# Norm scaling moved behind the products, residuals in quarters, and presets awaited later, in an eight-core decoder layer

## The chip, the cores and the metric

The kernel runs on eight cores of one Trainium2 chip as one program. Each core computes 128 of the 1024 prompt tokens and one of the eight sample rows of 4 tokens, so 132 columns at its end. The time is device microseconds of the slowest core. An execution ends when the last core has ended.

## The reference, cut to what matters

The layer is computed in float32. The part around the change is this, for the core's own tokens:

```
h = h + _rmsnorm(mix @ lw["w_out"], lw["mix_post_g"])
f = _swiglu(_rmsnorm(h, lw["ffn2_pre_g"]), lw["ffn2_wg"], lw["ffn2_wu"], lw["ffn2_wd"])
h = h + 0.5 * _rmsnorm(f, lw["ffn2_post_g"])
gp = jax.nn.sigmoid(_rmsnorm(h, lw["ple_pre_g"]) @ lw["w_ple_gate"])
h = h + _rmsnorm(gp * (pemb @ lw["w_ple_proj"]), lw["ple_post_g"])
```

`_rmsnorm(x, g)` divides x by the root of the mean of its squares over the 1024 channels and multiplies by g. `_swiglu(x, wg, wu, wd)` is `(silu(x @ wg) * (x @ wu)) @ wd` with 2816 hidden channels. Ahead of this stands a recurrent stage (RWKV-7: `S = S * w + sa * b + v * k` per token and head), which the kernel solves in chunks of 64 tokens with triangular systems.

## The kernel before, in words

A core runs through its phases one after the other: the first FFN over all earlier tokens, the input projections, attention for the prompt and the sample, then the recurrent stage (`rwkv_phase`) and the tail (`tail_phase`). Each phase is a block in which every engine has its own list of instructions, in the order written. Engines meet at semaphores only; a wait stops everything that stands behind it on that engine. Channels lie on the 128 partitions, in 8 groups of 128 (`KC`); `W` is 132 columns.

**Recurrent stage.** `RwkvSchedule` lists jobs for nine tiles (tile 0 is the 4 sample tokens, the others 128 prompt tokens each): preparation of tile i+1, solving of tile i and the chain of states of tile i-1 are interleaved, and every engine walks this one list. Tile 0's preparation (`prep_of(0)`: products `wa` for decay and gate, the mix, the `scan`, the exclusive sum `excl`, exponentials `expo`, operands up to `bt`) stands first, and its first solving job is `prodb`. Ahead of the list, POOL zeroes six tiles and VectorE's boundary column (L2370 to L2372). VectorE waits for all seven (`zeroed`), compacts masks and an identity (L2521 to L2527), and writes five copies of that identity into the `step` tiles (L2531, semaphore `preset`). TensorE and ScalarE wait for `preset` before their first job, POOL for `zeroed` and `compacted`. SP loads 512 KB weight units into a ring of 12 (`RING_UNITS`, L2897), one more for each that TensorE has used.

**Tail.** TensorE makes the gated merge (L3004), the output product (L3014), and sums squares with a matrix of ones (`pe_sum`, L2923). The residual (L3138, L3140) scales `f` by the norm's reciprocal `rb` and adds it to `h`, each as one operation on 128x1056. The norm before the second FFN then squares `h` on ScalarE, sums on TensorE, takes the root (L2929) and the reciprocal (L2934), multiplies `h` by gain (`hg`, L3145) and by `rb` (`u`, L3149). The second FFN has 22 passes: two units of gate and up products (L3042) on `u`, silu on ScalarE (L3099), the product `hidden` on VectorE (L3161), and one pass later the down product (L3029) into three PSUM banks. Then come two units of projections (L3053), the norm of the FFN's output (its blocks taken out one by one by ScalarE, L3080 and L2919), the second residual, the next norm, 8 gate units (L3066), a sigmoid (L3110), a product (L3168), the last norm and residual, and one store of `h` (L2993).

Of the kernel before, what the change touches and what calls it, by code (L numbers as in the profile page):

```python
# [2202 lines left out]
def rwkv_phase(nc, env, masks, early, proj, state_in, stream, near_u, gates, ob, wkv_prompt, wkv_sample):  # L2203
# [11 lines left out]
    with Phase(nc) as ctx:  # L2215
# [47 lines left out]
        N_ZEROED, N_COMPACTED = 7, 10  # L2263
# [152 lines left out]
        def _(act):  # L2416
            act.wait_ge(consts_in, 16 * 7)
            act.wait_ge(parity, 2)
            act.wait_ge(preset, 1 + plan.DIAGONAL_LEVELS)
            for job in jobs:  # L2420
                kind, t, a = job
                m = NPAIR * size(t)
# [93 lines left out]
        def _(dve):  # L2516
            dve.wait_ge(consts_in, 16 * 7)
            dve.wait_ge(zeroed, N_ZEROED)
# [9 lines left out]
            dve.wait_ge(compacted, N_COMPACTED)  # L2528
            spread = small_ident[:, :].rearrange("p (a t) -> p a t", a=1).broadcast_to([P, H2, 32])
            for x in [step[:, n, :, :] for n in range(plan.DIAGONAL_LEVELS)] + [step5[:, :, 32:]]:  # L2530
                dve.tensor_copy(x, spread).then_inc(preset, 1)  # L2531
            dve.wait_ge(preset, 1 + plan.DIAGONAL_LEVELS)
# [9 lines left out]
            for job in jobs:  # L2542
                kind, t, a = job
                m, n = NPAIR * size(t), size(t)
# [361 lines left out]
class OwnNorm:  # L2906
# [29 lines left out]
    def spread(self):  # L2936
        return self.rb[:, :].rearrange("p (a t) -> p a t", a=1).broadcast_to([P, KC, W])


def tail_phase(nc, env, stream, oa, ob, h1_dram, gates_in, pemb, gains, y_out):  # L2940
# [3 lines left out]
    with Phase(nc) as ctx:  # L2944
# [6 lines left out]
        h, hg, f, sq, u = (sb(n, [P, KC, W]) for n in ("h", "hg", "f", "sq", "u"))  # L2951
# [3 lines left out]
        emb, half = sb("emb", [P, 2, W]), sb("half", [P, 2, KC])  # L2955

# [9 lines left out]
        h_done, hg_done, u_done, scaled = sem("h_done"), sem("hg_done"), sem("u_done"), sem("scaled")  # L2966
        silu_done, hidden_done = sem("silu_done"), sem("hidden_done")
        ple_sig, ple_done = sem("ple_sig"), sem("ple_done")
        block = ctx.enter_context(nc.Block())

# [26 lines left out]
        def _(pe):  # L2997
# [22 lines left out]
            for c in range(KC):  # L3020
                ffn_pre.pe_sum(pe, c)
# [12 lines left out]
            pe.wait_ge(u_done, 1)  # L3034
            for n in range(NF):

                wait(pe, hidden_done, n - 1)
                for a in range(2):
                    unit = gate_no(n) + a
                    stream.ready(pe, unit)  # L3040
                    for c in range(KC):
                        mm = pe.matmul(ps_w[:, 2 * (n % 2) + a, 0:W], stream.block(unit, c), u[:, c, :],  # L3042
                                       start=c == 0, stop=c == KC - 1)
                    mm.then_inc(used, 1)
                if n > 0:
                    down(n - 1)
            down(NF - 1)
            pe.wait_ge(emb_in, 16)
            for k in range(2):
# [5 lines left out]
                mm.then_inc(used, 1)  # L3055
            for c in range(KC):
                ffn_post.pe_sum(pe, c)
            for c in range(KC):
                ple_pre.pe_sum(pe, c)
            pe.wait_ge(u_done, 2)  # L3060
            for n in range(KC):
                stream.ready(pe, GATE + n)

                wait(pe, ple_sig, n - len(gate_banks) + 1)
# [4 lines left out]
                if n > 1:  # L3069
                    ple_post.pe_sum(pe, n - 2)  # L3070
# [330 lines left out]
```

## Time and profile before

| | us |
|---|---|
| timed runs | 1703.67, 1708.92, 1710.37 (median 1708.92) |
| profiled execution | 1700.09 |
| its span, slowest core (4) | 1698.3 |
| its fastest core (6) | 1679.8 |
| recurrent stage on core 4 | 1103.3 to 1486.6 |
| tail on core 4 | 1486.6 to the end |

The page shows one core, the slowest. TensorE is busy 93% of the span and holds nearly all of it; VectorE is at 39% and ScalarE at 23%. A busy TensorE is not always a fast one: the clock it was granted is 1.0 or 0.5 of full speed, and the page's row for it falls below full from the recurrent stage on. What waits inside the last 600 us is read from the timeline; the rows are in the section below. Times in them count from the start of the span. A row of the timeline gives start, duration, engine, line, operation, operands with shapes, and in brackets the idle time of the engine before it with what ended it. For matmuls in float32 the trace holds two records each, so "x16" is 8 matmuls.

### The profile page before, as it was taken

The page shows a single profiled execution, that of the slowest core. Times are in us where ns is not written, and L with a number is a line of the kernel's source. Part 1 is how long each engine was busy: PE and PEld are TensorE (multiplying, and loading weights), DVE is VectorE, ACT ScalarE, POOL GpSimd, SP SyncE. Part 2 cuts the span into 40 slices and gives each one's busy share as a digit, 9 for nine tenths or more (in the row PEclk, how much of TensorE's full clock was granted, in tenths as well). Part 3 has the DMA queues.
Part 4 walks back from the last instruction along what each step waited for, and adds up shares of the span by engine and source line. Part 5 has one row for each costly group of instructions (what it writes and reads, how often), then busy time and mean ns, then how long its engine had stood idle before and what let it go on. Part 6 is the DMA issues. An engine that isn't in the chain of part 4 may idle for free. (4 is left out here: it accounts for less than half of the span.)

```text
span 1698.3 us, 37529 instructions; the slowest of 8 cores (1679.8 to 1698.3 us)
## 1 busy us (share of the span) xinstructions
PE 1581.6 (93%) x17056; PEld 1458.6 (86%) x17056; DVE 667.0 (39%) x1197; ACT 390.1 (23%) x698; POOL 76.4 (4%) x86
## 2 busy tenths in 40 slices
PE   8999999999999999999999989858888989789996
PEld 6999999999999999987999657547777777689995
DVE  4443534525435345269332344454434343221003
ACT  5211111111111111127210224343232331120012
POOL 0000000000000000000100123021001011000000
PEclk9999999999999999999999989857767677799997
DMA  5211211111112111223224427150111101167980
GB/s 155 75 38 38 75 38 38 50 60 41 38 38 75 38 38 50 71 67 85 79 90 125 106 83 216 46 165 16 40 40 40 40 28 30 44 215 230 291 272 14
DMA packets 60574, 140.92 MB, mean 83 GB/s; under 512 B 14776, under 2 KB 29664, under 8 KB 60128
## 3 DMA queue, kind: packets, MB, share of 16 engines
q1 hardware_dynamic: 57680, 128.57, 25.6%
q0 software_dynamic: 2304, 9.44, 1.8%
q8 instruction: 135, 2.21, 0.6%
q10 hardware_dynamic: 432, 0.52, 0.1%
q14 instruction: 23, 0.19, 0.0%
HBM read 131.85 MB, written 6.64 MB: 82 GB/s over the span
## 5 line engine op out<-in xcount | busy, mean ns | idle before, releaser
L99 PE MATMUL f_psg<-f_u_hi,f_w_hi 128*128 128x344 f32 (+1 forms) x672 | 219.1, 326 | 8.9 <-DVE f_u_lo L891 4.9
L99 PE MATMUL f_psu<-f_u_hi,f_w_hi 128*128 128x344 f32 (+1 forms) x672 | 215.2, 320 | 0.0
L100 PE MATMUL f_psu<-f_u_lo,f_w_hi 128*128 128x344 f32 (+1 forms) x672 | 214.8, 320 | 0.0
L100 PE MATMUL f_psg<-f_u_lo,f_w_hi 128*128 128x344 f32 (+1 forms) x672 | 214.8, 320 | 0.0
L101 PE MATMUL f_psg<-f_u_hi,f_w_lo 128*128 128x344 f32 (+1 forms) x672 | 214.7, 319 | 0.0
L101 PE MATMUL f_psu<-f_u_hi,f_w_lo 128*128 128x344 f32 (+1 forms) x672 | 214.5, 319 | 0.0
L99 PE MATMUL f_psd<-f_hid_hi,f_w_hi 128*128 128x344 f32 (+1 forms) x528 | 171.1, 324 | 2.2 <-DVE f_w_lo L768 1.5
L100 PE MATMUL f_psd<-f_hid_lo,f_w_hi 128*128 128x344 f32 (+1 forms) x528 | 168.7, 320 | 0.0
L101 PE MATMUL f_psd<-f_hid_hi,f_w_lo 128*128 128x344 f32 (+1 forms) x528 | 168.6, 319 | 0.0
L752 ACT ACTIVATE f_w_hi<-f_raw 128x1024 fp32r<-128x1024 f32 x63 | 65.5, 1054 | 372.6 <-PE f_psg L101 143.2
L986 DVE TENSOR_TENSOR c_x<-c_x,f_psd 128x344 f32<-128x344 f32 (+1 forms) x240 | 122.4, 510 | 62.8 <-PE f_psd L101 62.5
L99 PEld LDWEIGHTS f_psg<-f_u_hi,f_w_hi 128*128 128x128 f32 x672 | 126.6, 188 | 18.8 <-DVE f_u_lo L317 6.8
L757 DVE TENSOR_TENSOR f_w_lo<-f_raw,f_w_hi 128x1024 fp32r<-128x1024 f32 x53 | 64.0, 1224 | 161.4 <-ACT f_w_hi L752 161.4
L100 PEld LDWEIGHTS f_psg<-f_u_lo,f_w_hi 128*128 128x128 f32 x672 | 126.6, 188 | 0.6
L99 PEld LDWEIGHTS f_psu<-f_u_hi,f_w_hi 128*128 128x128 f32 x672 | 126.7, 189 | 0.0
L101 PEld LDWEIGHTS f_psg<-f_u_hi,f_w_lo 128*128 128x128 f32 x672 | 126.7, 189 | 0.0
L101 PEld LDWEIGHTS f_psu<-f_u_hi,f_w_lo 128*128 128x128 f32 x672 | 126.7, 189 | 0.0
L100 PEld LDWEIGHTS f_psu<-f_u_lo,f_w_hi 128*128 128x128 f32 x672 | 126.5, 188 | 0.0
L99 PEld LDWEIGHTS f_psd<-f_hid_hi,f_w_hi 128*128 128x128 f32 x528 | 99.3, 188 | 6.7 <-DVE c_x L986 2.2
L100 PEld LDWEIGHTS f_psd<-f_hid_lo,f_w_hi 128*128 128x128 f32 x528 | 99.5, 188 | 0.2
L101 PEld LDWEIGHTS f_psd<-f_hid_hi,f_w_lo 128*128 128x128 f32 x528 | 99.3, 188 | 0.0
L3042 PE MATMUL tl_psw<-tl_u,ws_raw 128*128 128x132 f32 x704 | 84.2, 279 | 2.8 <-DVE tl_u L3149 2.8
(413 smaller groups left out, 2204.0 us busy)
## 6 DMA issues: line engine op xcount, KB each, us to landing
ws_raw<-in_tail_units SPq DMA_DIRECT2D x92, 512.0 KB, 5.5
f_raw<-in_ffn_gu SPq DMA_DIRECT2D x42, 512.0 KB, 4.6
f_raw<-in_ffn_d SPq DMA_DIRECT2D x22, 512.0 KB, 3.7
ws_raw<-in_w_in_units SPq DMA_DIRECT2D x16, 512.0 KB, 10.0
f_raw<-in_w_in_units SPq DMA_DIRECT2D x12, 512.0 KB, 4.1
proj<-c_x SPq DMA_DIRECT2D x9, 516.0 KB, 4.0
c_old<-in_x SPq DMA_DIRECT2D x12, 344.0 KB, 3.3
f1y_raw<-in_w_in_units SPq DMA_DIRECT2D x8, 512.0 KB, 5.0
```

Source lines behind the costliest of these rows:

```text
L99: pe.matmul(out, w_hi, x_hi, start=start, stop=False)
L100: pe.matmul(out, w_hi, x_lo, start=False, stop=False)
L101: return pe.matmul(out, w_lo, x_hi, start=False, stop=stop)
L752: act.activation(w_hi[:, w_slot(s, u), :], raw[:, slot, :], ACT.Copy).then_inc(hi_done, 1)
L757: dve.tensor_tensor(w_lo[:, to, :], raw[:, u % 3, :], w_hi[:, to, :], ALU.subtract).then_inc(lo_done, 1)
L986: dve.tensor_tensor(a, a, ps_d[:, n % 2, 0:live_width(t)], ALU.add).then_inc(added, 1)
L3042: mm = pe.matmul(ps_w[:, 2 * (n % 2) + a, 0:W], stream.block(unit, c), u[:, c, :], start=c == 0, stop=c == KC - 1)
```

## The change

In the recurrent stage:
- TensorE and ScalarE wait for the presets only at the first solving job (`prodb` of tile 0), and VectorE writes them there, behind the operands of tile 0.
- POOL zeroes two tiles first (`e_c` and the boundary column) and the other four in front of the first `excl`; the `step` tile is not zeroed any more. VectorE does not wait for zeroes before it compacts.

In the tail:
- The products of the second FFN and of the last gate use `hg` (h times gain) in place of `u`, and `rb` is multiplied in afterwards, on VectorE: `gated` and `raised` for each FFN pass, and one operation for each gate unit. The tiles `u` and their operations go.
- The residuals run in four quarters of two channel groups (`piece`), each scaled, added and multiplied by the gain; TensorE's first gate and up units and the first gate unit of the last stage are computed as the quarters come. The sums of squares of these two norms stand behind those units.
- The FFN's output is squared by bank on ScalarE and taken out by bank on VectorE; its sums stand between the two halves of the projections.
- The last residual has its gain multiplied in for each unit (`weighted`), runs in quarters, and stores each quarter by itself.

On VectorE, at the start of the recurrent stage (`rw_step` and the tile named after it are the presets, `rw_k` the mix, `rw_cum` the scan), before:

```order
L2525 TENSOR_TENSOR rw_even<-c_masks 128x1
L2527 TENSOR_SCALAR rw_even<-rw_even 128x1
L2531 COPY rw_step<-rw_small_ident 128x256 x4
L2531 COPY rw_step<-rw_small_ident 128x8x32
L2537 SCALAR_TENSOR_TENSOR rw_k<-rw_dif,ri_par,ri_raw_s 128x4 x4
L2562 TENSOR_TENSOR rw_kk<-rw_k,ri_par 128x16
L2566 SCALAR_TENSOR_TENSOR rw_cum<-ri_starts,rw_sg 128x16
```

The same presets after the change, between the last operands of tile 0 and the first result of a solving product:

```order
L2615 TENSOR_TENSOR rw_a_in<-rw_kk,rw_a_in 128x16
L2619 SCALAR_TENSOR_TENSOR rw_at<-rw_kk,rw_ex 128x16
L2633 TENSOR_TENSOR rw_bonus<-rw_ps,rw_v 128x16
L2625 TENSOR_TENSOR rw_bt<-rw_a_in,rw_cum 128x16
L2543 COPY rw_step<-rw_small_ident 128x256 x4
L2543 COPY rw_step<-rw_small_ident 128x8x32
L2665 TENSOR_TENSOR rw_xt<-rw_ps,rw_small_masks 4x4x4 x2
```

The five copies have moved behind the whole preparation of tile 0, sixteen instructions down.

On TensorE, from the output product to the first FFN passes (`tl_psn` rows are sums of squares, `tl_psw` gate and up products, `tl_psf` with `tl_hidden` down products), before:

```order
L3014 MATMUL tl_psf<-tl_mix,ws_raw 128x132 x8
L2923 MATMUL tl_psn<-tl_sq,c_ones 128x132 x10
L3042 MATMUL tl_psw<-tl_u,ws_raw 128x132 x32
L3029 MATMUL tl_psf<-tl_hidden,ws_raw 128x132 x8
L3042 MATMUL tl_psw<-tl_u,ws_raw 128x132 x16
```

The same place after the change:

```order
L3040 MATMUL tl_psf<-tl_mix,ws_raw 128x132 x8
L2938 MATMUL tl_psn<-tl_sq,c_ones 128x132 x2
L3065 MATMUL tl_psw<-tl_hg,ws_raw 128x132 x16
L2938 MATMUL tl_psn<-tl_sq,c_ones 128x132 x8
L3080 MATMUL tl_psw<-tl_hg,ws_raw 128x132 x16
L3053 MATMUL tl_psf<-tl_hidden,ws_raw 128x132 x8
```

Eight of the ten sums now stand behind the first pair of units, and the products read `tl_hg`.

On TensorE, behind the FFN (`tl_emb` rows are projections, `tl_psn` sums of squares, the others gate units), before:

```order
L3029 MATMUL tl_psf<-tl_hidden,ws_raw 128x132 x16
L3053 MATMUL tl_psw<-tl_emb,ws_raw 128x132 x16
L2923 MATMUL tl_psn<-tl_sq,c_ones 128x132 x16
L3066 MATMUL tl_psw<-tl_u,ws_raw 128x132 x8
L3066 MATMUL tl_psf<-tl_u,ws_raw 128x132 x16
```

And after:

```order
L3053 MATMUL tl_psf<-tl_hidden,ws_raw 128x132 x16
L3091 MATMUL tl_psw<-tl_emb,ws_raw 128x132 x8
L3098 MATMUL tl_psn<-tl_sq,c_ones 128x132 x8
L3091 MATMUL tl_psw<-tl_emb,ws_raw 128x132 x8
L3108 MATMUL tl_psw<-tl_hg,ws_raw 128x132 x8
L2938 MATMUL tl_psn<-tl_sq,c_ones 128x132 x8
L3108 MATMUL tl_psf<-tl_hg,ws_raw 128x132 x16
```

The sixteen sums are split in two eights, one between the projections and one behind the first gate unit.

The diff, cut to its core:

```diff
+        TILE_PREP = set(job[0] for t in range(TILES) for job in plan.prep_of(t))
+        def first_solving(jobs):
+            return next(job for job in jobs if job[0] not in TILE_PREP and job[0] != "own_gate")
...
         def _(pool):
+            pool.memset(e_c[:, :, :], 0.0).then_inc(zeroed, 1)
             pool.memset(early.raw[:, 0, :, 0:1], 0.0).then_inc(zeroed, 1)
-            for x in (xt[:, :, :, :], s[:, 0, :], e_c[:, :, :], xf[:, :, :, :], step5[:, :, :], step[:, :, :, :]):
-                pool.memset(x, 0.0).then_inc(zeroed, 1)
-            pool.wait_ge(zeroed, N_ZEROED)
-            pool.wait_ge(compacted, N_COMPACTED)
+            pool.wait_ge(zeroed, 2)
             for job in jobs:
                 kind, t, a = job
+                if job == ("excl", 0, 0):
+                    for x in (xt[:, :, :, :], s[:, 0, :], step5[:, :, :], xf[:, :, :, :]):
+                        pool.memset(x, 0.0).then_inc(zeroed, 1)
+                if job == ("seed", 0, 0):
+                    pool.wait_ge(zeroed, N_ZEROED)
+                    pool.wait_ge(compacted, N_COMPACTED)
...
         def _(act):
             act.wait_ge(consts_in, 16 * 7)
-            act.wait_ge(parity, 2)
-            act.wait_ge(preset, 1 + plan.DIAGONAL_LEVELS)
             for job in jobs:
+                if job == first_solving(jobs):
+                    act.wait_ge(parity, 2)
+                    act.wait_ge(preset, 1 + plan.DIAGONAL_LEVELS)
...
         def _(dve):
             dve.wait_ge(consts_in, 16 * 7)
-            dve.wait_ge(zeroed, N_ZEROED)
...
             for job in jobs:
+                if job == first_solving(jobs):
+                    preset_steps()
...
         def _(pe):
             pe.wait_ge(consts_in, 16 * 7)
-            pe.wait_ge(preset, 1 + plan.DIAGONAL_LEVELS)
             for job in plan.pe_jobs:
+                if job == first_solving(plan.pe_jobs):
+                    pe.wait_ge(preset, 1 + plan.DIAGONAL_LEVELS)
...
-            sp.wait_ge(h_done, 3)
-            sp.dma_start(y_out, h[:, :, :]).then_inc(env.y_stored, 16)
-            sp.wait_ge(env.y_stored, 16)
+            for p in range(PIECES):
+                sp.wait_ge(h_done, 2 * PIECES + p + 1)
+                sp.dma_start(y_out[:, piece(p), :], h[:, piece(p), :]).then_inc(env.y_stored, 16)
+            sp.wait_ge(env.y_stored, 16 * PIECES)
...
-            for c in range(KC):
-                ffn_pre.pe_sum(pe, c)
...
-            pe.wait_ge(u_done, 1)
+            def first_gate_and_up():
+                stream.ready(pe, gate_no(0))
+                stream.ready(pe, gate_no(0) + 1)
+                for p in range(PIECES):
+                    pe.wait_ge(hg_done, p + 1)
+                    for a in range(2):
+                        for c in range(piece(p).start, piece(p).stop):
+                            mm = pe.matmul(ps_w[:, a, 0:W], stream.block(gate_no(0) + a, c), hg[:, c, :],
+                                           start=c == 0, stop=c == KC - 1)
+                        if p == PIECES - 1:
+                            mm.then_inc(used, 1)
+            first_gate_and_up()
+            for c in range(KC):
+                ffn_pre.pe_sum(pe, c)
...
+            projected(0)
             for c in range(KC):
-                ffn_post.pe_sum(pe, c)
-            for c in range(KC):
-                ple_pre.pe_sum(pe, c)
-            pe.wait_ge(u_done, 2)
+                pe.wait_ge(bank_squared, c // PER_BANK + 1)
+                mm = pe.matmul(ffn_post.bank, env.ones[:, :], sq[:, c, :], start=c == 0, stop=c == KC - 1)
+            mm.then_inc(ffn_post.summed, 1)
+            projected(1)
             for n in range(KC):
...
+                    if n == 0:
+                        pe.wait_ge(hg_done, PIECES + c // (KC // PIECES) + 1)
...
+                if n == 0:
+                    for c in range(KC):
+                        ple_pre.pe_sum(pe, c)
...
-            for c in range(KC):
-                sum_out(ffn_post, c, place(ps_f, c), half[:, 0, :])
+            for b in range(3):
+                cs = in_bank(b)
+                act.activation(sq[:, cs, :], ps_f[:, b, 0:(cs.stop - cs.start) * W]
+                               .rearrange("p (c t) -> p c t", t=W), ACT.Square).then_inc(bank_squared, 1)
...
-                dve.tensor_tensor(f[:, :, :], f[:, :, :], norm.spread(), ALU.mult).then_inc(scaled, 1)
-                dve.wait_ge(scaled, n)
-                dve.tensor_tensor(h[:, :, :], h[:, :, :], f[:, :, :], ALU.add).then_inc(h_done, 1)
+                for p in range(PIECES):
+                    cs, m = piece(p), (n - 1) * PIECES + p + 1
+                    dve.tensor_tensor(f[:, cs, :], f[:, cs, :], norm.spread_over(KC // PIECES), ALU.mult)\
+                        .then_inc(scaled, 1)
+                    dve.wait_ge(scaled, m)
+                    dve.tensor_tensor(h[:, cs, :], h[:, cs, :], f[:, cs, :], ALU.add).then_inc(h_done, 1)
+                    dve.wait_ge(h_done, m)
+                    dve.tensor_tensor(hg[:, cs, :], h[:, cs, :], by_channel(g, cs), ALU.mult).then_inc(hg_done, 1)
...
             for n in range(NF):
+                dve.wait_ge(used, gate_no(n) + 1)
+                wait(dve, silu_done, n - 1)
+                dve.tensor_tensor(gated[:, n % 2, :], ps_w[:, 2 * (n % 2), 0:W], ffn_pre.rb[:, :], ALU.mult)\
+                    .then_inc(gate_out, 1)
                 dve.wait_ge(used, gate_no(n) + 2)
+                dve.tensor_tensor(raised[:, n % 2, :], ps_w[:, 2 * (n % 2) + 1, 0:W], ffn_pre.rb[:, :], ALU.mult)\
+                    .then_inc(up_out, 1)
...
+            def ple_gate(n):
+                dve.wait_ge(used, GATE + n + 1)
+                dve.tensor_tensor(mix[:, n, :], gate_banks[n % len(gate_banks)], ple_pre.rb[:, :], ALU.mult)\
+                    .then_inc(ple_out, 1)
```

## Rows read from the trace of the kernel before

**Rows 1.** The page's first line: span and the range over the cores.

```profile
span 1698.3 us, 37529 instructions; the slowest of 8 cores (1679.8 to 1698.3 us)
```

**Rows 2.** Busy time by stretch: PE, PEld, DVE, ACT, POOL; granted clock; DMA share, GB/s.

```profile
1103.20:1110.10 6.90, 0.00 (x0) 0.00 (x0) 3.35 (x18) 0.00 (x0) 3.36 (x8) 0.50 0.84 212
...
1525.30:1529.20 3.90, 3.84 (x16) 3.53 (x16) 0.85 (x1) 1.34 (x8) 0.00 (x0) 0.50 0.00 0
...
1531.90:1652.40 120.50, 120.49 (x1058) 120.50 (x1059) 6.45 (x22) 6.16 (x22) 0.00 (x0) 0.99 0.89 279
```

**Rows 3.** Timeline, start of the recurrent stage, several engines.

```profile
1103.30 0.52 POOL L2372 MEMSET rw_xt<- 128x512 f32 x1
...
1106.49 0.31 DVE L2521 COPY rw_small_masks<-c_masks 32x160 f32<-32x160 f32 x1 [4.06 <-POOL rw_step L2372]
...
1108.92 1.09 DVE L2531 COPY rw_step<-rw_small_ident 128x256 f32<-128x256 f32 x5
1110.05 0.62 DVE L2537 SCALAR_TENSOR_TENSOR rw_k<-rw_dif,ri_par,ri_raw_s 128x4 f32<-128x4 f32 x4
...
1110.16 1.87 PE L2732 MATMUL rw_ps<-ri_lw,ri_lora 64*128 64x4 f32 x16 [8.12 <-DVE rw_step L2531]
...
1112.82 0.19 DVE L2566 TENSOR_TENSOR_SCAN rw_cum<-ri_starts,rw_sg 128x16 f32<-128x16 f32 x1 [1.94 <-ACT rw_a_in L2478]
...
1117.06 0.35 PE L2775 MATMUL rw_ps<-rw_at,rw_bt 64*4 64x4 f32 x16 [0.44 <-DVE rw_bt L2611]
```

**Rows 4.** Timeline, from the first norm's reciprocal to the first down product.

```profile
1521.30 0.98 DVE L2934 RECIPROCAL tl_n_rb<-tl_n_sd 128x132 f32<-128x132 f32 x1 [17.28 <-ACT tl_n_sd L2929]
...
1524.89 1.73 ACT L2919 ACTIVATE tl_sq<-tl_h 128x132 f32<-128x132 f32 x8 [3.73 <-DVE tl_h L3140]
...
1525.26 3.89 PE L2923 MATMUL tl_psn<-tl_sq,c_ones 128*128 128x132 f32 x16 [5.23 <-ACT tl_sq L2919]
...
1531.91 8.89 PE L3042 MATMUL tl_psw<-tl_u,ws_raw 128*128 128x132 f32 x64 [2.76 <-DVE tl_u L3149]
...
1540.64 1.96 PE L3029 MATMUL tl_psf<-tl_hidden,ws_raw 128*128 128x132 f32 x16
```

**Rows 5.** Timeline, from the FFN's end to the first gate unit.

```profile
1652.44 0.37 ACT L3080 ACTIVATE tl_f<-tl_psf,tl_half 128x132 f32<-128x132 f32 x1 [5.12 <-PE tl_psf L3029]
...
1657.84 0.37 ACT L2929 ACTIVATE tl_n_sd<-tl_psn,c_eps 128x132 f32<-128x132 f32 x1 [0.54 <-PE tl_psn L2923]
...
1668.92 3.89 PE L3066 MATMUL tl_psw<-tl_u,ws_raw 128*128 128x132 f32 x16 [2.77 <-DVE tl_u L3149]
```

**Rows 6.** DMA issues, FFN loop: count, KB each, median us to landing.

```profile
ws_raw<-in_tail_units SPq DMA_DIRECT2D x64, 512.0 KB, 5.7
```

**Rows 7.** Timeline, from the last gate unit to the store.

```profile
1685.61 1.96 PE L3066 MATMUL tl_psf<-tl_u,ws_raw 128*128 128x132 f32 x16
...
1690.34 0.98 DVE L2934 RECIPROCAL tl_n_rb<-tl_n_sd 128x132 f32<-128x132 f32 x1 [0.42 <-ACT tl_n_sd L2929]
...
1692.65 1.26 DVE L3140 TENSOR_TENSOR tl_h<-tl_h,tl_f 128x1056 f32<-128x1056 f32 x1
1693.93 0.34 SPq L2993 DMA_DIRECT2D out_y<-tl_h  x1
```

**Rows 8.** Timeline, VectorE: two dependent operations and an independent one.

```profile
1172.07 0.42 DVE L2694 TENSOR_TENSOR rw_s_sum<-rw_s,rw_ps 128x256 f32<-128x256 f32 x1 [2.08 <-PE rw_ps L2879]
1172.52 0.43 DVE L2697 TENSOR_TENSOR rw_s<-rw_s_sum,rw_e_c 128x256 f32<-128x256 f32 x1
1172.86 0.68 DVE L2611 TENSOR_TENSOR rw_bt<-rw_a_in,rw_cum 128x512 f32<-128x512 f32 x1
```

**Rows 9.** Groups by line, tail: busy us, mean ns; idle before, releaser.

```profile
L3161 DVE TENSOR_TENSOR tl_hidden<-tl_silu,tl_psw 128x132 f32<-128x132 f32 x22 | 6.4, 293 | 110.8 <-PE tl_psw L3042 110.8
```

**Rows 10.** DMA issues, the last store and a load of 128 KB.

```profile
out_y<-tl_h SPq DMA_DIRECT2D x1, 528.0 KB, 2.9
...
rw_s<-in_state SPq DMA_DIRECT2D x1, 128.0 KB, 2.3
```

More of the change, by code:

```diff
@@ L3041, in _, with projected @@
                     for c in range(KC):
-                        mm = pe.matmul(ps_w[:, 2 * (n % 2) + a, 0:W], stream.block(unit, c), u[:, c, :],
+                        mm = pe.matmul(ps_w[:, 2 * (n % 2) + a, 0:W], stream.block(unit, c), hg[:, c, :],
                                        start=c == 0, stop=c == KC - 1)
                     mm.then_inc(used, 1)
-                if n > 0:
-                    down(n - 1)
+                down(n - 1)
             down(NF - 1)
             pe.wait_ge(emb_in, 16)
-            for k in range(2):
+            def projected(k):
                 stream.ready(pe, PROJ + k)
@@ L3083, in squares_of_h @@
             def squares_of_h(norm, n):
-                act.wait_ge(h_done, n)
                 for c in range(KC):
+                    act.wait_ge(h_done, (n - 1) * PIECES + c // (KC // PIECES) + 1)
                     norm.act_square(act, h[:, c, :], c)
             act.wait_ge(halved, 2)
-            for c in range(KC):
+            for c in range(KC - 1):
                 act.wait_ge(used, OUT + c + 1)
                 sum_out(mix_post, c, single[c % len(single)], gains["mix_post_g"])
+            last = single[(KC - 1) % len(single)]
+            act.wait_ge(used, OUT + KC)
+            mix_post.act_square(act, last, KC - 1)
+            act.activation(f[:, KC - 1, :], last, ACT.Copy, scale=gains["mix_post_g"][:, KC - 1:KC]).then_inc(f_out, 1)
             mix_post.act_root(act)
@@ L3160, in _ @@
                     dve.wait_ge(used, down_no(n - 2) + 1)
-                dve.tensor_tensor(hidden[:, n % 2, :], silu[:, n % 2, :], ps_w[:, 2 * (n % 2) + 1, 0:W], ALU.mult)\
+                dve.tensor_tensor(hidden[:, n % 2, :], silu[:, n % 2, :], raised[:, n % 2, :], ALU.mult)\
                     .then_inc(hidden_done, 1)
-            dve.wait_ge(f_out, 2 * KC)
-            residual(ffn_post, 2)
-            normed(ple_pre, 2, gains["ple_pre_g"])
+            dve.wait_ge(used, PROJ)
+            for b in range(3):
+                cs = in_bank(b)
+                dve.wait_ge(bank_squared, b + 1)
+                dve.tensor_tensor(f[:, cs, :], ps_f[:, b, 0:(cs.stop - cs.start) * W]
+                                  .rearrange("p (c t) -> p c t", t=W), by_channel(half[:, 0, :], cs), ALU.mult)\
+                    .then_inc(f_out, 1)
+            dve.wait_ge(f_out, KC + 3)
+            residual(ffn_post, 2, gains["ple_pre_g"])
+            ple_pre.dve_inverse(dve)
+            dve.wait_ge(ple_pre.ready, 1)
+            def ple_gate(n):
+                dve.wait_ge(used, GATE + n + 1)
+                dve.tensor_tensor(mix[:, n, :], gate_banks[n % len(gate_banks)], ple_pre.rb[:, :], ALU.mult)\
+                    .then_inc(ple_out, 1)
+            ple_gate(0)
             for n in range(KC):
@@ L3168, in _ @@
                 dve.tensor_tensor(f[:, n, :], mix[:, n, :], place(ps_w, n), ALU.mult).then_inc(ple_done, 1)
-            dve.wait_ge(ple_done, KC)
-            dve.wait_ge(ple_post.squared, KC)
-            dve.tensor_tensor(f[:, :, :], f[:, :, :], by_channel(half[:, 1, :]), ALU.mult).then_inc(weighed, 1)
-            dve.wait_ge(weighed, 1)
-            residual(ple_post, 3)
+                dve.scalar_tensor_tensor(out=weighted[:, n, :], in0=mix[:, n, :], scalar=half[:, 1, n:n + 1],
+                                         in1=place(ps_w, n), op0=ALU.mult, op1=ALU.mult).then_inc(ple_weighted, 1)
+                if n + 1 < KC:
+                    ple_gate(n + 1)
+            dve.wait_ge(ple_weighted, KC)
+            ple_post.dve_inverse(dve)
+            dve.wait_ge(ple_post.ready, 1)
+            for p in range(PIECES):
+                cs = piece(p)
+                dve.tensor_tensor(weighted[:, cs, :], weighted[:, cs, :], ple_post.spread_over(KC // PIECES), ALU.mult)\
+                    .then_inc(y_scaled, 1)
+                dve.wait_ge(y_scaled, p + 1)
+                dve.tensor_tensor(h[:, cs, :], h[:, cs, :], weighted[:, cs, :], ALU.add).then_inc(h_done, 1)
 class Env:
```

71 lines of the change are left out of this document (38 added, 33 removed).

## Prediction

> **What bounds the kernel now.** I first read the spans. The time is that of the slowest of eight cores, and the cores differ by 18.5 us for the same amount of work [rows 1]. So a few microseconds can come or go by which core is last. Then I read the busy time by stage. In the second FFN TensorE is busy 120.49 of 120.50 us at a clock of 0.99, while DMA takes 0.89 of its share: there TensorE is the bound, and the change takes no matmul away [rows 2]. What it can take away lies where TensorE stands still or runs at the lower of its two clocks (1.2 instead of 2.4 GHz). There are four such places: the start of the recurrent stage (TensorE 0.00 us busy of 6.90), the norm between the third residual and the second FFN, the two norms between that FFN and the last gate products, and the store at the end. The timeline of each gives the terms.
>
> **Start of the recurrent stage.** Now POOL's memsets begin at 1103.30. VectorE waits for them until 1106.49, compacts masks for 2.43 us, and writes the presets for 1.13 us (1108.92 to 1110.05). TensorE's first product, which reads none of these, starts at 1110.16, because one wait for the presets stands ahead of all its jobs. The scan at 1112.82 then waits 1.94 us for ScalarE's gates, and the first solving product starts at 1117.06, as soon as VectorE's last operand is there [rows 3].
> After the change TensorE's first products and ScalarE's gates run beside VectorE's compaction. VectorE: stage start 1103.3, compaction 2.43, then the mix (0.62) and the product behind it (0.2), so the scan stands at about 1106.5 with its gates ready. From scan to solving product took 4.24 us (1117.06 - 1112.82), and the presets are now in front of that product: 1.13 more. That gives 1111.9, **5.2 us earlier**. The presets are moved and not saved, because TensorE still waits for them where it would otherwise go on.
> POOL's four remaining memsets stand ahead of the first exclusive sum. All six took 3.2 us before, so they end by 1107.1 at the latest, about when the scan ends; ScalarE needs that sum only after a function load and two exponentials. I cost them at nothing. Bounds: 3.2 us if only the memset wait goes, 8.1 us if all of TensorE's idle time before its first product goes.
>
> **Norm before the second FFN.** The reciprocal starts at 1521.30, TensorE sums squares in 3.89 us at half clock, starts the first gate product at 1531.91, and reaches the first down product at 1540.64: 19.34 us [rows 4]. The row of the sums holds 16 records for 8 matmuls, so a matmul costs 0.486 us at half clock. At full clock the down group of 8 takes 1.8 us (1.96 with its pipeline), so 0.225 each.
> In the new order VectorE does scale, add and gain on a quarter at a time. A 128x264 operation is not in the trace; 128x256 takes 0.42 us, a dependent one starts 0.45 after the one before, an independent one 0.34 [rows 8]. A quarter thus costs 0.45 + 0.45 + 0.34 = 1.24 us, and the first is ready 1.33 after the reciprocal's 1.01. Products start at 1523.6, the last quarter is ready at 1527.4, its four matmuls end at 1528.3, the eight sums at 1530.1, and the second pair of units (3.6) at 1533.7, where the first down product can go. The root, the reciprocal and the chain to the first hidden block (together 2.4 us behind the sums) are ready by 1532.5 and lie beside that second pair. So 7.0 us are gained at full clock.
> TensorE will not be at full clock throughout. After the idle stretch its sums ran at 0.50 [rows 2], and in the new order 3.6 us of the 5.23 us that it stood idle before them [rows 4] still stand ahead of the first quarter. All 16 products and 8 sums at half clock cost 7.8 + 3.9 instead of being hidden behind VectorE, which leaves 1.7; with the second pair at half clock too (3.6 more) the term falls to -1.9. But from the second quarter on, TensorE at half clock has work without a gap (1.94 us of matmuls per 1.24 us), which is how it came back to full clock behind 1531.91. I take **5.5 us**, nearer to the full-clock end.
> The Trainium skill, "VectorE: DVE Perf Modes", section "The DRAIN you can't avoid", has the next operation start only once the pipeline of the one before is empty, which speaks against pieces. The rows show an independent operation starting 0.08 us before the end of its predecessor [rows 8]. By the rule a quarter would cost 1.35 us and each chain of quarters would be 0.3 us longer; by the rows it is 1.24.
>
> **FFN loop.** Each of the 22 passes gets two VectorE operations more, about 0.29 us each [rows 9]. VectorE is idle for 5 us of a 5.4 us pass, and behind the up product stand two of them in a row, 0.68 us with hand-over, in front of a down product that TensorE reaches 3.6 us later. Cost nothing. The weight loads land 5.7 us after issue, steady over the loop, while the ring holds 12 units of 1.8 us, so they have some 16 us to spare [rows 6].
>
> **Norms behind the FFN.** ScalarE starts at 1652.44 (call it E); the root of the first norm starts at E + 5.40 [rows 5], because 16 ScalarE operations on single blocks stand before it. Now three squares by bank (the same 1056 columns that took 1.73 us as eight [rows 4]) run beside half the projections (1.8), then the eight sums take 1.8: root at E + 3.6, gain 1.8. The other half of the projections and VectorE's three evacuations lie beside the root. From root to the first gate product took 11.08 us, and from there to the end of the last gate product (1687.57 [rows 7]) 18.65, 29.73 in all. New: root and hand-over 0.47, reciprocal 1.01, first quarter 1.33, three more 3.72, two matmuls 0.5, together 7.0; eight sums 1.8; seven more gate units of 1.8 and five sums between them 1.1: 22.5. Gain 7.2, together with the root's 1.8 it is 9.0 at full clock. In this stretch a quarter feeds TensorE only two matmuls (0.45 us of 1.24), so I expect some time at half clock around the first unit and its sums: sums at half clock would cost 2.1 more, the next unit 1.8 more. I take 1.2 off: **7.8 us**; bounds 3.0 and 9.0.
>
> **End.** One scaling (0.33) comes in front of the last sigmoid. Four quarters of two operations take 3.2 us where two whole ones took 2.57 [rows 7]. The last store is 132 KB instead of 528 KB: a 128 KB load landed in 2.3 us, the whole store in 2.9 [rows 10]. Loss 0.33 + 0.7 - 0.6 = **0.4 us**; bounds -0.2 and 1.0.
>
> **Sum.** 5.2 + 5.5 + 7.8 - 0.4 = 18.1 us. Against the profiled execution (1700.09 us, its span 1698.3 and 1.8 around it) that is 1682.0. That execution lies 0.5% under the median of the timed runs, 1708.92, so I take the sum from the median: **1690.8 us**.
>
> **Rivals.**
> 1. *The clock stays low through both stretches of quarters*, because TensorE gets its work in small bursts between gaps. For it: sums at 0.50 behind every idle stretch [rows 2], first gate unit 3.89 us instead of 1.8 [rows 5]. Against it: the idle stretch ahead of the second place is only about 1 us long (E + 5.4 to E + 6.4), and at half clock the first place leaves no gaps. The terms become 5.2 + 1.7 + 3.0 - 0.7 = 9.2: 1699.7 us. The Trainium skill, "TensorE: Matmul & The Clock Gate", section "HAM oscillation — how this bites in real kernels", describes this re-throttling between bursts; by that rule alone this would be the result. Rows 2 agree with it for a stretch without any work; for bursts no row here shows it.
> 2. *The earlier start is lost again in the recurrent stage*, whose chain runs between both clocks for 380 us. For it: the cores' spread. Against it: no wait there is on anything at a fixed time; the weights were asked for at the stage's start and are used 40 us later. 18.1 - 5.2 = 12.9: 1696 us.
> 3. *Slower: the longer hidden chain reaches TensorE.* Place: the 21 passes with a down product behind a gate and up pair. It begins when raising and multiplying take more than the 3.6 us of the next pair; each 0.1 us past it costs 2.1 us, and from 4.9 us on it outweighs the 18.1 and a further 8.5. Rows give 0.68, so the operations would have to be seven times as slow, through two engines reading PSUM at once. At 5 us: 1720 us.
> 4. *The drawing of the slowest core hides the gain*: timed runs of one program lie 6.7 us apart. About 1702.
>
> **How the numbers follow.** This kernel's measurement cannot tell changes under 0.5% (8.5 us) from none. Chances: forecast 0.62, rival 1 0.16 (half of it under 0.5%), rival 2 0.12, rival 3 0.04, rival 4 0.06. Faster: 0.62 + 0.08 + 0.12 = 0.82, less 0.01 for the forecast's own edge; same: 0.08 + 0.06 + 0.01 = 0.15; slower 0.04. The bounds of the terms add to 3.3 us (3.2 - 1.9 + 3.0 - 1.0) and 24.3 us (8.1 + 7.0 + 9.0 + 0.2). All of them at one end is unlikely, so I take a gain of 8 to 23 us off 1708.9 and add 2 to 5 us for the spread of the runs (1703.67 to 1710.37): 1681 to 1703 us.
>
> **What would show it.** The first product of the recurrent stage within 1 us of its start, the first solving product 8.6 us behind it instead of 13.8. TensorE's first gate product 2.3 us behind the first norm's reciprocal, the down product 13 to 15 us behind it instead of 19.3. From the last down product to the end of the last gate product 27 us instead of 35. The FFN's passes still 5.4 us. I am wrong if the passes grow, if the lower clock covers both stretches of quarters, or if the recurrent stage from its first solving product to its end has grown by as much as its start has shrunk.

## The result and the profile after

The changed kernel took 1689.74 us (median of four runs, 1684.47 to 1693.31), the kernel before beside it 1708.87 us: ratio 0.9894, 95% interval 0.9863 to 0.9925, that is 19.1 us less. Forecast were 1690.8 us and 18.1 us less. The rows below account for 14.6 us, so a part of this agreement is chance.

The first line of the page, and the stretch ahead of the recurrent stage on core 0 and on core 2 (columns as in [rows 2]):

```profile
span 1691.4 us, 37622 instructions; the slowest of 8 cores (1671.7 to 1691.4 us)
...
950.00:1100.00 150.00, 132.20 (x1030) 89.00 (x1030) 64.14 (x119) 57.09 (x108) 30.29 (x42) 0.94 0.42 112
...
950.00:1120.00 170.00, 154.93 (x1026) 102.30 (x1028) 63.38 (x119) 57.43 (x108) 30.34 (x42) 0.78 0.36 99
```

The profiled execution (1693.31 us) is only 6.8 us shorter than that of before. Core 2 does the same attention as core 0 at a granted clock of 0.78 instead of 0.94 (an average over both levels, 1.2 and 2.4 GHz) and enters the recurrent stage at 1119.6 us; six of the eight cores enter it between 1098 and 1104. Nothing is changed there. The mean over the eight cores is what the rows can be held against: it fell by 11.3 us (1690.7 to 1679.3), made up of a start of the stage 3.3 us later, a stage 2.7 us shorter (377.95 to 375.21) and a tail, from the first merge product to the end, 11.9 us shorter (211.13 to 199.23). The table has the terms of the forecast, each read on all eight cores from the same rows as shown below for one.

| mean of eight cores | before | after | gain | forecast |
|---|---|---|---|---|
| stage start to first solving product | 13.82 | 11.38 | 2.4 | 5.2 |
| first norm's reciprocal to first down product | 19.42 | 13.96 | 5.5 | 5.5 |
| last down product to end of last gate product | 34.23 | 27.88 | 6.4 | 7.8 |
| from there to the end | 10.51 | 10.37 | 0.1 | -0.4 |

**Start of the recurrent stage**, timeline of core 2, answering to [rows 3]:

```profile
1119.56 0.12 POOL L2374 MEMSET rw_e_c<- 128x32 f32 x1 [44.88 <-POOLq L82]
...
1119.59 0.31 DVE L2531 COPY rw_small_masks<-c_masks 32x160 f32<-32x160 f32 x1 [0.86 <-PEq L82]
...
1119.60 1.88 PE L2747 MATMUL rw_ps<-ri_lw,ri_lora 64*128 64x4 f32 x16 [1.26 <-PEq L82]
...
1121.25 0.98 POOL L2381 MEMSET rw_xf<- 128x1024 f32 x1
...
1121.61 0.66 DVE L2532 COPY rw_small_ident<-c_ident 32x32 f32<-32x32 f32 x1
...
1123.00 0.61 DVE L2549 SCALAR_TENSOR_TENSOR rw_k<-rw_dif,ri_par,ri_raw_s 128x4 f32<-128x4 f32 x4
...
1123.74 0.18 DVE L2580 TENSOR_TENSOR_SCAN rw_cum<-ri_starts,rw_sg 128x16 f32<-128x16 f32 x1
...
1128.01 2.85 DVE L2543 COPY rw_step<-rw_small_ident 128x256 f32<-128x256 f32 x5
...
1128.78 1.93 POOL L2393 TENSOR_TENSOR rw_dif<-ri_raw 128x1024 f32<-128x1024 f32 x1
...
1130.92 0.35 PE L2790 MATMUL rw_ps<-rw_at,rw_bt 64*4 64x4 f32 x16 [3.12 <-DVE rw_step L2543]
```

TensorE's first product does stand at the stage's start, and the scan no longer waits for gates. But the compaction takes 3.4 us (2.43 before) and the presets, 1.09 us before, take 2.85, and GpSimd's subtraction of tile 1 lies inside them. The same presets by line (count, then minimum, median and maximum of one in ns), and the small identity copies of the compaction, which took 0.16 us each before:

```profile
L2543 DVE COPY rw_step<-rw_small_ident x5: 289/303/1976, 1128.0 to 1128.9; 128x256 f32<-128x256 f32 x5
...
L2532 DVE COPY rw_small_ident<-c_ident x4: 158/405/658, 1119.8 to 1121.6; 32x32 f32<-32x32 f32 x4
```

One copy of the five takes 1.98 us, as long as the subtraction (1.93). Of the identity copies two are slow, 0.58 and 0.66, each beside a memset, and a third takes 0.23; the 32x160 mask copies between them keep their 0.31. The Trainium skill, "SBUF — State Buffer", section "Who interferes with whom", says that a VectorE copy in its two-port mode and a GpSimd operation share one pair of ports, and that whichever comes first keeps it for its whole instruction. The trace agrees: each of the three slow copies ends 0.03 to 0.15 us behind the end of the GpSimd operation beside it.

**Norm before the second FFN**, core 2, answering to [rows 4]:

```profile
1526.28 0.98 DVE L2949 RECIPROCAL tl_n_rb<-tl_n_sd 128x132 f32<-128x132 f32 x1 [17.28 <-ACT tl_n_sd L2944]
...
1528.81 6.32 PE L3065 MATMUL tl_psw<-tl_hg,ws_raw 128*128 128x132 f32 x32 [4.06 <-DVE tl_hg L3194]
1534.96 1.96 PE L2938 MATMUL tl_psn<-tl_sq,c_ones 128*128 128x132 f32 x16
...
1540.36 1.85 PE L3053 MATMUL tl_psf<-tl_hidden,ws_raw 128*128 128x132 f32 x15
```

Products begin 2.53 us behind the reciprocal, the sums that took 3.89 us at half clock take 1.96, and the down product comes at 14.08 us instead of 19.34 (core 4).

**Norms behind the FFN**, core 2, answering to [rows 5], and then the same place on core 3:

```profile
1652.16 1.18 ACT L3152 ACTIVATE tl_sq<-tl_psf 128x396 f32<-128x396 f32 x3 [4.76 <-PE tl_psf L3053]
...
1655.77 0.37 ACT L2944 ACTIVATE tl_n_sd<-tl_psn,c_eps 128x132 f32<-128x132 f32 x1 [1.12 <-PE tl_psn L3098]
...
1658.76 0.69 PE L3108 MATMUL tl_psw<-tl_hg,ws_raw 128*128 128x132 f32 x4 [1.24 <-DVE tl_hg L3194]
...
1659.95 1.06 PE L3108 MATMUL tl_psw<-tl_hg,ws_raw 128*128 128x132 f32 x4 [0.50 <-DVE tl_hg L3194]
...
1663.55 3.66 PE L2938 MATMUL tl_psn<-tl_sq,c_ones 128*128 128x132 f32 x16
```

```profile
1658.13 0.69 PE L3108 MATMUL tl_psw<-tl_hg,ws_raw 128*128 128x132 f32 x4 [1.24 <-DVE tl_hg L3194]
...
1659.32 0.72 PE L3108 MATMUL tl_psw<-tl_hg,ws_raw 128*128 128x132 f32 x4 [0.50 <-DVE tl_hg L3194]
...
1662.43 1.96 PE L2938 MATMUL tl_psn<-tl_sq,c_ones 128*128 128x132 f32 x16
```

Both cores have the same gaps ahead of the first two bursts (1.24 and 0.50 us) and the same first burst, yet on core 2 the clock falls within the second burst (1.06 us instead of 0.72), and it sums at half clock where core 3 does at full. From the last down product to the end of the last gate product it is 29.0 us on cores 0, 1, 2 and 5, and 26.8 on the other four.

**End**, core 2, answering to [rows 7]: the last sum on VectorE, and the four stores as one row.

```profile
1686.16 2.77 SPq L3019 DMA_DIRECT2D out_y<-tl_h  x4
...
1688.14 0.43 DVE L3249 TENSOR_TENSOR tl_h<-tl_h,tl_weighted 128x264 f32<-128x264 f32 x1
```

From that sum's end to the end of the span it is 2.9 us, as on the other cores; before it was 4.4 on core 4 and 4.1 on the other seven. From the first to the last down product it takes 111.76 us in both kernels, so the longer hidden chain reaches no down product.

In some of the executions traced for the experiments, pairs of cores or all eight are granted a clock of 0.81 in the FFN instead of 1.00 (below, cores 2 and 0 of experiment 1, whose tail is that of before), and their tails are 24 to 28 us longer, so rows of the tail are read on cores at 1.00.

```profile
1530.00:1640.00 110.00, 110.00 (x810) 110.00 (x810) 4.97 (x17) 5.05 (x18) 0.00 (x0) 0.81 0.77 238
...
1530.00:1630.00 100.00, 100.00 (x891) 100.00 (x890) 5.55 (x19) 5.04 (x18) 0.00 (x0) 1.00 0.87 289
```

### The profile page after: what moved, and what is told of

Same layout as the page of the kernel before. It is cut to its first block and busy times, and to the rows that moved or that the text cites. A ratio compares the mean times of both kernels' runs of the same rounds, so it can differ in the third digit from the quotient of the medians.

```text
span 1691.4 us, 37622 instructions; the slowest of 8 cores (1671.7 to 1691.4 us)
## 1 busy us (share of the span) xinstructions
PE 1590.8 (94%) x17056; PEld 1461.2 (86%) x17056; DVE 686.0 (41%) x1281; ACT 389.7 (23%) x685; POOL 75.6 (4%) x85
## 5 line engine op out<-in xcount | busy, mean ns | idle before, releaser
L2730 PE MATMUL rw_ps<-c_near_u,ws_raw 128*128 128x132 f32 x256 | 78.6, 397 | 4.8 <-ACT c_gates L2473 4.8
```

What stands on the lines that cost most here:

```text
L2730: mm = pe.matmul(bank[:, 0:W], stream.block(t, a), near_u[:, a, :], start=a == 0, stop=a == KC - 1)
```

## Experiments

The time is that of the slowest core, and its median moves with the core that is drawn. So for experiments 1, 2, 9 and 10 I give two other numbers beside it, over all cores of all timed executions of a kernel: the median span of a core, and the mean over the shorter half. Where the two differ shows how far they can be trusted, some 3 us. Times are compared with the kernel before on the same chip; experiments 1 to 4, 5 to 8, and 9 and 10 ran on one chip each. Experiments 3 to 8 were timed one to three times each and are read by their rows alone.

**1. The start alone.** The kernel before with the diff's part on `rwkv_phase`.

> The kernel before with the change to the recurrent stage alone. Theory (from the rows of the changed kernel: first solving product 11.35 us behind the stage's start instead of 13.8): 2.5 us shorter than before, ratio 0.9985, and the same 11.35 us in its trace on every core. Rival A, the forecast's size: 5.2 us shorter, first solving product 8.6 us behind the start. Rival B, the earlier start is lost inside the stage: no change in time, the stage from its first solving product to its end grows by 2 to 3 us.

First solving product 11.37 us behind the start on seven cores; stage 375.19 us, 2.8 less than before and the same as with the whole change. On the eighth, core 7, the product stands at 12.56, where its first identity copy takes 2.32 us and ends 0.03 us behind the last of four memsets in a row:

```profile
1115.46 2.32 DVE L2532 COPY rw_small_ident<-c_ident 32x32 f32<-32x32 f32 x1
...
1116.80 0.95 POOL L2381 MEMSET rw_xf<- 128x1024 f32 x1
```

Median 1734.36 us against 1745.87; the median core (64 spans against 88) is 2.3 us shorter, the shorter half 1.0 us longer, so the times do not tell 2.5 us from none. The rows do: the theory's size holds and rival A's doesn't. Rival B cannot be settled by this trace alone, since stage lengths of traces with the same start differ by as much; experiment 10 takes it up with all traces.

**2. The tail alone.** The kernel before with the diff's part on the tail.

> The kernel before with the change to the tail alone. Theory (rows: 207 us from the merge to the last store's issue become 195 to 198, and 1.6 us go at the end): 12 us shorter than before, ratio 0.993. Rival: the tail carries nearly the whole measured gain of 19.2 us, because the slowest core is drawn otherwise when its cores reach the end: ratio 0.989.

Median 1732.88 us against the same 1745.87; the median core is 11.5 us shorter, the shorter half 9.9. From the merge to the end it is 199.0 and 197.7 us on the two cores at 1.00 (2 and 3), 12 to 13.4 less than the mean before. The theory holds by these rows, so the surplus over the rows is not in the tail.

**3. GpSimd waits for the presets.**

```diff
                 if kind == "diff":
+                    if t == 1:
+                        pool.wait_ge(preset, 1 + plan.DIAGONAL_LEVELS)
```

> The changed kernel, with one wait more on GpSimd: its 128x1024 subtraction of tile 1 waits until VectorE has written the presets. Theory, VectorE's copies stand still while GpSimd works: the five copies take 1.1 to 1.9 us instead of 2.85 (three small GpSimd operations of 0.27 us each still lie beside them), and the first solving product stands 9.6 to 10.4 us behind the stage's start instead of 11.35. Rival, the copies are slow by themselves at this place (other source, other neighbours): 2.85 us and 11.35 us as before.

```profile
1108.62 1.16 DVE L2545 COPY rw_step<-rw_small_ident 128x256 f32<-128x256 f32 x5
...
1109.83 0.35 PE L2792 MATMUL rw_ps<-rw_at,rw_bt 64*4 64x4 f32 x16 [1.42 <-DVE rw_step L2545]
1109.86 1.89 POOL L2395 TENSOR_TENSOR rw_dif<-ri_raw 128x1024 f32<-128x1024 f32 x1 [0.43 <-DVE rw_step L2545]
```

With the subtraction behind them the presets take 1.16 us, and the product stands 9.67 us behind the start on seven of the eight cores (10.85 on core 1, whose first identity copy takes 2.32 us as in experiment 1). That is the theory at its lower end: the three small GpSimd operations cost almost nothing, the one large one cost 1.7 us.

**4. Presets beside the products.** TensorE waits for them at `off` of tile 0, ScalarE at `grow`.

```diff
-                if job == first_solving(plan.pe_jobs):
+                if job == ("off", 0, 1):
                     pe.wait_ge(preset, 1 + plan.DIAGONAL_LEVELS)
```

> The changed kernel, with TensorE's and ScalarE's wait for the presets moved on from the first solving job to the first job that reads them (the first off product and the first grow of tile 0). Theory, the presets then lie in VectorE's idle time of 2.8 us behind the operands: first solving product 8.5 to 9.0 us behind the stage's start instead of 11.35, and VectorE's first masked copy out of PSUM (14.1 us behind the start now) 2 to 2.5 us earlier. Rival, VectorE becomes the bound: the product is early but that masked copy waits for the presets and gains under 1 us.

```profile
1107.64 2.86 DVE L2543 COPY rw_step<-rw_small_ident 128x256 f32<-128x256 f32 x5
...
1107.87 0.35 PE L2790 MATMUL rw_ps<-rw_at,rw_bt 64*4 64x4 f32 x16 [0.44 <-DVE rw_bt L2625]
...
1110.62 0.35 DVE L2665 TENSOR_TENSOR rw_xt<-rw_ps,rw_small_masks 4x16 f32<-4x16 f32 x2
```

The presets are as slow as in the changed kernel, and no longer in front of anything: product at 8.69 us, masked copy at 11.44 instead of 14.12. The copy gains 2.7 us and not under 1, so the rival falls. The stage is 370.9 us long on the mean.

**5. TensorE kept busy while it waits for quarters.**

```diff
+            for c in range(14):
+                pe.matmul(ps_w[:, 3, 256:256 + W], env.ones[:, :], mix[:, c % KC, :], start=True, stop=True)
             first_gate_and_up()
...
+            def beat():
+                pe.matmul(ps_w[:, 2, 2 * W:3 * W], env.ones[:, :], emb[:, 0, :], start=True, stop=True)
+            for c in range(4):
+                beat()
...
+                    if n == 0 and c in (1, 3, 5):
+                        beat()
```

> The changed kernel, with matmuls of no use where TensorE waits for quarters: 14 ahead of the first gate and up units, 4 ahead of the last gate's first unit and one behind each of its first three quarters. Theory, the half clock behind the idle stretch costs 1.3 us at the first place and 2.2 us at the second on those cores that have it there: first down product 12.7 us behind the first norm's reciprocal instead of 14.0, and from the last down product to the end of the last gate product 26.8 us on all cores (now 26.8 on four cores and 29.0 on the other four). Rival, VectorE's quarters set the pace and not the clock: 14.0 us, and 26.8 or 29.0 as now, or up to 1 us more where the added matmuls get in the way.

TensorE on core 0, first place and then the sums of the second place:

```profile
1504.92 3.31 PE L3071 MATMUL tl_psw<-tl_mix,c_ones 128*128 128x132 f32 x28
1509.15 4.92 PE L3065 MATMUL tl_psw<-tl_hg,ws_raw 128*128 128x132 f32 x32 [0.92 <-DVE tl_hg L3204]
1513.90 1.96 PE L2938 MATMUL tl_psn<-tl_sq,c_ones 128*128 128x132 f32 x16
...
1642.00 1.96 PE L2938 MATMUL tl_psn<-tl_sq,c_ones 128*128 128x132 f32 x16
```

First down product at 12.68 us on all eight cores, last stretch 26.78 us on all eight. The theory holds to a tenth: the clock cost 1.1 to 1.4 us at the first place, and 2.2 us on four cores at the second.

**6 and 7. Residuals in one piece, and in halves.** `PIECES = 1` and `PIECES = 2` in place of 4.

> The changed kernel with each residual in one piece (norm scaling still behind the products). Theory, quarters bring about half of the gain of the first place: the first gate product stands 4.9 us behind the first norm's reciprocal instead of 2.5, the first down product 16 to 16.5 us instead of 14.0 (before: 19.3); from the last down product to the end of the last gate product 29 to 31 us, about 2 us more than now. Rival, the pieces' own costs (an operation more for each piece, TensorE in bursts) eat what they bring: first down product at 14 to 14.5 us and the last stretch as long as now.

> The changed kernel with residuals in halves. Theory: between the two others, first gate product 3.3 us behind the reciprocal, first down product at 14.3 to 15 us, last stretch 0.5 to 1 us longer than with quarters. Rival (quarters are too fine, TensorE gets only 0.45 us of work for each 1.28 us): the last stretch is 0.5 to 1 us shorter than with quarters, because TensorE's work comes with fewer gaps and its clock stays up.

First the products of one piece (core 3), then those of halves (core 2) with the last gate's first unit:

```profile
1502.86 6.42 PE L3065 MATMUL tl_psw<-tl_hg,ws_raw 128*128 128x132 f32 x32 [6.54 <-DVE tl_hg L3194]
```

```profile
1504.88 5.51 PE L3065 MATMUL tl_psw<-tl_hg,ws_raw 128*128 128x132 f32 x32 [4.88 <-DVE tl_hg L3194]
...
1634.84 1.14 PE L3108 MATMUL tl_psw<-tl_hg,ws_raw 128*128 128x132 f32 x8 [2.06 <-DVE tl_hg L3194]
1636.86 1.17 PE L3108 MATMUL tl_psw<-tl_hg,ws_raw 128*128 128x132 f32 x8 [0.87 <-DVE tl_hg L3194]
1637.86 1.96 PE L2938 MATMUL tl_psn<-tl_sq,c_ones 128*128 128x132 f32 x16
```

One piece: first product at 5.00, down product at 16.80 (0.3 later than the theory's range), last stretch 29.85 us (means). So of the gain at the first place 2.8 us come from quarters and 2.6 from the rest of the change there (19.42 to 16.80: scaling and sums behind the products); at the second place 2.0 and 4.4. Halves: first product 3.35, down product 14.1 to 14.5 us on the six cores at 1.00; the last stretch 26.32 us on five of them and 27.1 on the sixth, against 26.8 or 29.0 with quarters. At the first place halves cost 0.2 us on the mean (14.2 against 13.96), less than the theory's 0.3 to 1. At the second the rival holds, for two reasons. The clock stays up there on five of the six cores. And halves beat even quarters at full clock by 0.5 us: VectorE's chain of operations ends 5.3 us behind the reciprocal's start (core 2) instead of 6.2 (core 3 of the changed kernel), and TensorE then has 0.45 us more left to do.

**8. The compaction behind the operands too, and one store again** (with the edit of 4).

```diff
                 if job == first_solving(jobs):
-                    preset_steps()
+                    compact()
+                    dve.wait_ge(zeroed, N_ZEROED)
+                if job == ("seed", 0, 0):
+                    preset_steps()
...
+                    if t == 1:
+                        pool.wait_ge(compacted, N_COMPACTED)
...
+            sp.wait_ge(h_done, 3 * PIECES)
+            sp.dma_start(y_out, h[:, :, :]).then_inc(env.y_stored, 16)
```

> The kernel with the presets beside the products, and more: VectorE's compaction of masks is moved behind the operands of tile 0 too, the presets behind its first masked copy, and GpSimd's subtraction of tile 1 waits for the compaction; at the end the four stores are one again. Theory: the scan stands 2.7 us behind the stage's start instead of 4.2 (ScalarE's gates end there), the first solving product 7.2 us instead of 8.7, VectorE's first masked copy at 10 us instead of 11.4. Rival, the compaction behind the operands takes longer than the 2.8 us that TensorE needs to the masked copy: that copy stays at 11.4 us or later. End: theory, one store costs 1.3 us more from the last gate product to the end of the span (11.7 us instead of 10.4), since it starts with the last quarter and takes 4.1 us where the last of four takes 2.8. Rival: no difference.

Core 2, whose stage starts at 1099.0 us:

```profile
1101.72 0.19 DVE L2587 TENSOR_TENSOR_SCAN rw_cum<-ri_starts,rw_sg 128x16 f32<-128x16 f32 x1 [1.27 <-ACT rw_a_in L2491]
...
1105.97 0.35 PE L2797 MATMUL rw_ps<-rw_at,rw_bt 64*4 64x4 f32 x16 [0.44 <-DVE rw_bt L2632]
...
1108.73 0.35 DVE L2672 TENSOR_TENSOR rw_xt<-rw_ps,rw_small_masks 4x16 f32<-4x16 f32 x2 [0.48 <-PE rw_ps L2807]
```

Scan at 2.71, product at 6.96, masked copy at 9.71 us; stage 369.6 us (means). The identity copies of the compaction are back at 0.16 us on all eight cores. At the end 11.67 us with one store instead of 10.36 with four. Both theories hold.

**9. The changed kernel once more, and 10. all findings joined** (edits 5 and 8, four stores).

> The changed kernel once more, against the kernel before on this chip. By the rows its cores gain 2.7 us in the recurrent stage and 11.9 us from the merge to the end, 14.6 in all: ratio 0.9915. The first timing gave 19.2 us (0.9894, interval 0.9863 to 0.9925). Theory: the surplus of 4.6 us was the drawing of the slowest core and is not there again, ratio 0.990 to 0.993. Rival: the change saves something that these rows don't hold, ratio 0.989 or less again.

> The changed kernel with what the experiments found put together: the compaction and the presets behind the operands of tile 0, GpSimd's subtraction behind the compaction, TensorE's wait for the presets at the first job that reads them, and the added matmuls where TensorE waits for quarters; four stores. Theory, by rows: against the changed kernel 5.7 us less in the recurrent stage (mean length 369.6 instead of 375.2) and 2.4 us less from the merge to the end (196.8 instead of 199.2), 8 us in all; against the kernel before 22.7 us, ratio 0.987. Rival, a shorter start is lost again where the stage's chain runs between both clocks: 2.4 us less than the changed kernel only, ratio 0.990.

The median core took 1700.5 us before, 1687.8 changed and 1675.8 joined: 12.7 and 24.7 us less; the shorter halves 1692.2, 1677.8 and 1669.0: 14.4 and 23.2 less. The rows gave 14.6 and 22.7. The median time of the changed kernel was 1714.38 against 1726.81, a ratio of 0.993, and its shortest execution 1691.75 against 1711.19, one of 0.989, both without an interval. So the time of the slowest core does not decide between theory and rival; the spans speak for the theory. The joined kernel has a ratio of 0.983 to the kernel before, interval 0.9749 to 0.9911, which holds theory and rival both; its stage is 369.9 us long, and the tail takes 196.7 us on the six cores at 1.00.

Its rival (the start lost again) falls by the spans, 12.0 and 8.8 us under the changed kernel's where it has 2.4, and by the stage over the cores of all twelve traces, grouped by where the first solving product stands:

| first solving product (us) | cores | length of the stage | from that product to its end |
|---|---|---|---|
| 13.8 | 16 | 377.3 | 363.5 |
| 11.4 | 48 | 373.7 | 362.3 |
| 9.8 | 8 | 372.4 | 362.6 |
| 8.7 | 8 | 370.9 | 362.2 |
| 6.9 | 16 | 369.7 | 362.8 |

What was taken off the start came off the stage. It takes the groups to see it: the means of traces with the same start, 11.4 us, go from 371.6 to 375.2.

## Why the prediction was right, and where it was wrong

**Start of the recurrent stage: the term was mis-sized, 2.4 us instead of 5.2.** Two steps failed, both durations taken from a place where GpSimd stood still. "The presets are now in front of that product: 1.13 more" measured 2.85, because they had been moved beside GpSimd's subtraction; experiment 3 shows it by moving that away. "Compaction 2.43" took 3.4 (1119.59 to 1123.00), beside the memsets that VectorE no longer waits for; in experiment 8, clear of them, its copies have their old durations, and the slow core of experiment 1 lost 2.2 us in one copy beside them. Together they are 2.7 of the 2.8 us missing. I had costed the memsets only for the engine that waits for them, not for the ports. Taking the wait of TensorE as a given cost as much as both: the product needs no presets at all, and in experiment 4, with presets as slow as ever, it stands 2.7 us earlier.

**Norm before the second FFN: right in mechanism and size** (5.5). Between the half-clock and the full-clock bound the term lay where I put it, and experiment 5 prices what was left: 1.3 us. Pieces cost a pitch of 1.28 us, near the 1.24 worked out from rows. By the rule of the Trainium skill, "VectorE: DVE Perf Modes", section "The DRAIN you can't avoid", it was to be 1.35; the measurement decides for less.

**Norms behind the FFN: mechanism right, 6.4 instead of 7.8.** The root came at E + 3.6, as worked out, and the first product at E + 6.6, 0.2 later. Two sizes were off. The base was core 4 alone, one of three cores on which the clock came back late; here is TensorE on core 1 of the kernel before, behind the first gate unit:

```profile
1663.80 3.73 PE L3066 MATMUL tl_psw<-tl_u,ws_raw 128*128 128x132 f32 x16 [2.76 <-DVE tl_u L3149]
1667.37 3.76 PE L3066 MATMUL tl_psf<-tl_u,ws_raw 128*128 128x132 f32 x32
```

There the two next units take 3.76 us; on core 4 they took 4.85. Five of the eight cores had 33.6 us to lose, and the mean was 34.2 and not 35.2. And the new order takes 26.8 us at full clock, where 26.2 were worked out (35.2 less 9.0). The 1.2 us taken off for the half clock held on the mean (1.1) and on no core: it was 2.2 on four cores and nothing on the other four. A part of rival 1 thus came true, at one of its two places and on half of the cores: 2.2 of the 6.0 us (9.0 less 3.0) that it took off there. The Trainium skill, "TensorE: Matmul & The Clock Gate", section "HAM oscillation — how this bites in real kernels", describes a clock that falls again between bursts of products, there in waits for DMA. The trace agrees on cores 0, 1, 2 and 5, and not on the other four.

**End: +0.1 instead of -0.4.** The store term was under-sized: from the last sum to the end it is 1.3 us less on the mean of the cores (4.16 to 2.88), not 0.6, and experiment 8 loses these 1.3 us again with one whole store. The added operations cost 1.15 us, the forecast 1.0.

**The sum.** 14.6 us by rows, 12.7 to 14.4 by the spans of all cores, 19.1 by the first medians. The remaining 4 to 5 us are rival 4 with the opposite sign: which core is slowest was drawn differently in the two sets of runs. That it was the late cores of one set is argued from the spread; it is not shown. Rivals 2 and 3 fell, by the table of experiment 10 and by the 111.76 us of the FFN. Rival 1's own sum takes 0.7 us for the end where the term says 0.4; with 0.4 it comes to 1699.4 us.

## What to carry to other kernels

The whole-tile and identity copies of VectorE kept their duration only where GpSimd was quiet or its operations short: when a copy is moved, read what GpSimd runs at the new place, and when a wait on GpSimd is dropped, price its operations as company and not only as a wait. Ask of each moved wait which job reads the data, and put it there; the idle time behind the products held the whole preparation here. Where a stage differs between cores, read a term on all of them before it is sized.

## What the hardware showed that I had not expected

Cores of one execution, with the same instructions and the same gaps up to the second burst, come out of a stretch of bursts at different clocks: the eight sums behind the quarters ran at a granted clock of 0.51 (1.2 GHz) on core 2 and of 1.00 (2.4 GHz) on core 3, 3.66 and 1.96 us.

```profile
1663.50:1667.10 3.60, 3.60 (x19) 3.60 (x18) 0.00 (x0) 0.00 (x0) 0.00 (x0) 0.51 0.00 0
...
1662.40:1664.30 1.90, 1.90 (x19) 1.90 (x18) 0.00 (x0) 0.00 (x0) 0.00 (x0) 1.00 0.00 0
```

Matmuls whose result nobody reads were worth 3.6 us on such a core (14.08 and 28.96 us became 12.68 and 26.78). And a copy of 0.3 us stood for 1.98 us behind one GpSimd operation, where three small ones (0.26 to 0.28 us each) beside the same copies cost 0.1 us in all.
